# Casts moved to ScalarE at the end of attention and in the scan's carry part, with one GEMM tile between the last carry matmuls

**Trace summary.** The page is one execution under the profiler, slowest core; times in us unless marked ns, Lnnn a source line. Parts: engine busy times, 40 slices in busy tenths (PEclk is TensorE's granted clock), DMA queues, the critical chain, the costliest instruction groups (busy, mean ns, idle before and its releaser), DMA issues.

```text
span 1757.0 us, 25046 instructions
## 1 busy us (share of the span) xinstructions
PE 1565.6 (89%) x9869; PEld 1042.1 (59%) x9870; DVE 861.4 (49%) x1274; ACT 415.2 (24%) x818; POOL 482.2 (27%) x322
## 2 busy tenths in 40 slices
PE   4999998959999898888699999893999999999990
PEld 2688544748788785555578858762444444444440
DVE  2898402663436684447945863517333333333335
ACT  2432104322001123631200110025222222222221
POOL 2333201153643223333664554716000000000002
PEclk8899999979999998889889999996999999999995
DMA  9212512001221213319112412604999999999964
GB/s 324 92 48 96 144 48 84 12 1 48 96 96 48 97 49 144 135 59 333 48 48 96 168 50 97 240 29 116 377 429 428 429 429 428 429 429 429 429 253 173
DMA packets 66941, 329.95 MB, mean 188 GB/s; under 512 B 3868, under 2 KB 4236, under 8 KB 53824
## 3 DMA queue, kind: packets, MB, share of 16 engines
q1 hardware_dynamic: 58320, 292.56, 42.2%
q0 software_dynamic: 5504, 27.76, 4.6%
q10 hardware_dynamic: 3056, 8.79, 1.3%
HBM read 311.98 MB, written 17.13 MB: 187 GB/s over the span
## 4 chain that ended last, share of the span: by engine, by line
PE 75%; DVE 9%; DMA 9%; ACT 3%; issue 2%; POOL 1%; SPq 1%; ACTq 0%; DVEq 0%; POOLq 0%
PE bank L881 36%; PE bank L1220 9%; DMA arena<-in_w_exp_up_dram 6%; PE bank L1237 5%; PE bank L925 5%; PE bank L1198 4%; PE bank L957 3%; PE bank L1029 3%; PE bank L944 2%; DMA arena<-in_w_ada_dram 2%; PE bank L1227 1%; ACT arena L1434 1%; PE bank L1051 1%; PE bank L791 1%; PE bank L1132 1%
## 5 line engine op out<-in xcount | busy, mean ns | idle before, releaser
L563 POOL TENSOR_TENSOR ring_low<-arena,w_high 128x1024 fp32r<-128x1024 f32 x104 | 263.4, 2536 | 329.2 <-DVE w_high L1560 329.1
L1220 PE MATMUL bank<-arena 128*64 128x512 f32 x1056 | 234.0, 593 | 7.8 <-DMA arena<-in_w_exp_up_dram 6.3
L881 PE MATMUL bank<-hT_low,w_high 128*128 128x512 f32 x576 | 227.1, 394 | 0.0
L1560 DVE CAST w_high<-arena 128x1024 fp32r<-128x1024 f32 x104 | 95.7, 927 | 189.7 <-PE bank L881 138.7
L1220 PEld LDWEIGHTS bank<-arena 128*64 128x64 f32 x1056 | 75.1, 137 | 160.6 <-issue 146.6
L881 PE MATMUL bank<-h_high,w_high 128*128 128x512 f32 x384 | 152.0, 396 | 0.6 <-DVE arena L1785 0.6
L881 PE MATMUL bank<-h_high,ring_low 128*128 128x512 f32 x384 | 150.2, 391 | 0.0
L758 POOL DMA_DIRECT2D arena<-mod_scr x1 | 0.6, 566 | 498.9 <-ACT ms L1537 498.9
L1673 DVE SCALAR_TENSOR_TENSOR arena<-arena,vec 128x512 f32<-128x512 f32 (+1 forms) x156 | 133.5, 856 | 5.5
L1198 PEld LDWEIGHTS bank<-arena 128*128 128x128 bf16 x3264 | 103.3, 99 | 41.6 <-issue 41.6
L881 PEld LDWEIGHTS bank<-hT_low,w_high 128*128 128x128 f32 x576 | 110.1, 191 | 22.4 <-issue 0.2
(11 more groups left out here) (405 smaller groups left out, 2625.4 us busy)
## 6 DMA issues: line engine op xcount, KB each, us to landing
arena<-in_w_exp_gate_dram SPq DMA_DIRECT2D x32, 2048.0 KB, 17.2
arena<-in_w_exp_up_dram SPq DMA_DIRECT2D x32, 2048.0 KB, 19.9
arena<-in_w_exp_down_dram SPq DMA_DIRECT2D x32, 2048.0 KB, 18.3
arena<-in_w_in_dram SPq DMA_DIRECT2D x22, 2048.0 KB, 7.7
arena<-in_w_ada_dram SPq DMA_DIRECT2D x12, 2048.0 KB, 9.4
arena<-in_w_branch_dram SPq DMA_DIRECT2D x6, 2048.0 KB, 8.0
y_scr<-arena ACTq DMA_DIRECT2D x33, 256.0 KB, 7.8
arena<-a_scr POOLq DMA_DIRECT2D x4, 2048.0 KB, 9.3
```

What stands on the lines that cost most here:

```text
L563: g.tensor_tensor(raw_tile(u, ring_low), raw_tile(u), w_high[u % NHI].bitcast(f32), ALU.subtract).then_inc(w_lo, 1)
L881: ins = mm(bk(gi)[:, 0:n_tok], a[:, k, :], b, start=k + j == 0, stop=(k, j) == (KT - 1, 2))
L1220: ins = mm(bank[1 + j][at:at + BS, :], xg[:, k, :], w[:, k, :], start=k < 2, stop=k >= KT - 2)
L1560: v.tensor_copy(w_high[u % NHI], raw_tile(u)).then_inc(w_hi, 1)
```

**Timings so far.**

| what | value |
|---|---|
| time, median of 3 | 1759.5 us |
| the profiled execution: time, span | 1758.86 us, 1757.0 us |
| busy share of the span: PE, DVE, ACT, POOL | 89%, 49%, 24%, 27% |
| granted TensorE clock, whole span | 0.94 |
| granted clock 340 to 371, 371 to 389, 389 to 403 us | 1.00, 0.61, 0.77 |
| granted clock 804 to 853, 853 to 865, 865 to 870, 870 to 889 us | 0.96, 0.64, 0.52, 1.00 |
| 36 output matmuls (L957) at 358.44, ahead of the attention's last idle time | 7.81 us |
| first exponentials of head 0 (L1383) start | 280.22 us |
| eight operand subtractions on POOL (L570) from 371.20 | 11.45 us |
| weight subtraction on POOL (L563), mean of 104 | 2.54 us |
| share of the chain that ended last: PE, DVE, DMA | 75%, 9%, 9% |

**Reference program.**

```python
# mLSTM of 4 heads: in the kernel computed as attention with exponential weights
num = einsum('btsh,bshe->bthe', w * (q @ k), v) + ...
h_out = num / maximum(abs(den), exp(-m_t))
out = sigmoid(o) * rmsnorm(h_out)              # o: a projection of the input

# scan: chunk states carried forward and backward
s = dec * s + st                               # step(): one chunk after another
y = y_intra + einsum('bctgn,bcghpn,bctgh->bctghp', C, s_starts, exp(acs))
y = rmsnorm(y * silu(z))                       # ssd_out, after the skip term
# every branch: out += sigmoid(mg) * (branch @ w_branch)
```

**Change tried.** At the end of attention the eight casts of the input's high part move from VectorE to ScalarE; the four casts of o's weights move to VectorE's program ahead of attention, and their four subtractions on GpSimd ahead of its wait for the last v tile and its transfers of the maxima. In the carry part, the input's casts move to ScalarE ahead of the ten steps, their subtractions on GpSimd are spread over the steps, each chunk of y is gated when its last carry output is in, the first four mg2 weight casts move to ScalarE into slots in that order, and TensorE does mg2's first tile between the last two carry outputs.

```diff
--- before.py
+++ after.py
@@ -44,6 +44,7 @@
 WIDE = 96
 GST = 80
 N_MOD = 8
+Y_ORDER = (2, 1, 3, 0)
 Z_AT = ((0, 1, 2, 3), (4,), (5, 6), (7,))
 DT_MIN = 1e-18
 SUM_AT = 64
@@ -319,7 +320,7 @@
         ytmp = area(R0 + 21504, 2, D)
         zbuf = area(CH * NW, NC_LAT, D)
         neg_acs = area(R0 + 25600, 2, NC_ALL, SH)
-        junk = area(R0 + 18500, D)
+        junk = area(R0 + 6144, D)
         br2 = area(R0, KT, T)
         gate2 = area(R0 + 4096, KT, T)
 
@@ -492,6 +493,10 @@
         def bk(g):
             return bank[g % NB]
 
+        def hi_slot(u):
+
+            return w_high[u % NHI if u < unit_no[("mg2", 0)] else Y_ORDER[u % NHI]]
+
         def h_ready(eng, m):
 
             eng.wait_ge(act_read, read_no[place[("hN", m)]][1])
@@ -560,7 +565,7 @@
                 for m in range(lo, hi):
                     u = unit_no[(name, m)]
                     pool.wait_ge(w_hi, u + 1)
-                    g.tensor_tensor(raw_tile(u, ring_low), raw_tile(u), w_high[u % NHI].bitcast(f32), ALU.subtract).then_inc(w_lo, 1)
+                    g.tensor_tensor(raw_tile(u, ring_low), raw_tile(u), hi_slot(u).bitcast(f32), ALU.subtract).then_inc(w_lo, 1)
 
             def low_operand(n, whole, low, high, lo=0, hi=KT):
 
@@ -629,6 +634,7 @@
             pool.wait_ge(mx_ok, 1)
             pool.dma_start(m_scr, mx[0:HEADS, :, TC:]).then_inc(m_out, 16)
             pool.wait_ge(m_out, 16)
+            low_weights("o", 0, 4)
             pool.wait_ge(gemm_done, place[("v", 11)] + 1)
             for h in range(HEADS):
                 if h >= 2:
@@ -644,7 +650,7 @@
                     g.tensor_tensor(diag[d], mrow[h % 2][:, d, :].rearrange("p (i t) -> p i t", i=NC_LAT),
                                     mask[:, None, :].to_broadcast([P, NC_LAT, P]), ALU.add).then_inc(diag_ok, 1)
             low_operand(0, hT, hT_low, h_high1)
-            low_weights("o", 0, 8)
+            low_weights("o", 4, 8)
             low_weights("mg1", 0, 4)
             low_operand(1, br1, br1_low, br1_high)
             low_weights("mg1", 4, 8)
@@ -693,7 +699,8 @@
                 g.tensor_tensor(xw[:, d].rearrange("p (h e) -> p h e", h=SH),
                                 xtok[:, cc, :].rearrange("p (h e) -> p h e", h=SH),
                                 coef[:, d, cc, :, None].to_broadcast([P, SH, SP_]), ALU.mult).then_inc(xw_ok, 1)
-            low_operand(2, hT, hT_low, h_high2)
+                if n >= 2:
+                    low_operand(2, hT, hT_low, h_high2, n - 2, n - 1)
             low_weights("mg2", 0, 8)
             low_operand(3, br2, br2_low, br2_high)
             low_weights("wb2", 0, 8)
@@ -872,7 +879,7 @@
                 u, gi = unit_no[(name, m)], place[(name, m if idx is None else idx)]
                 pe.wait_ge(w_lo, u + 1)
                 freed(pe, gi)
-                w_h, w_l = w_high[u % NHI], raw_tile(u, ring_low)
+                w_h, w_l = hi_slot(u), raw_tile(u, ring_low)
                 for k in range(KT):
                     if ready is not None:
                         pe.wait_ge(h_low, ready + k + 1)
@@ -1103,9 +1110,10 @@
                              state[:, d, 256 * gq:256 * gq + 256], start=True, stop=True)
                 last_of(ins, inter_mm)
                 n_inter += 1
-
-            pe.wait_ge(op_lo, 24)
-            for m in range(4):
+                if d == 0:
+                    pe.wait_ge(op_lo, 24)
+                    tile_w3("mg2", 0, h_high2, hT_low)
+            for m in range(1, 4):
                 tile_w3("mg2", m, h_high2, hT_low)
             pe.wait_ge(ynorm, 4)
             for m in range(KT):
@@ -1397,6 +1405,10 @@
                 exps(h, 0)
                 exps(h, 1)
 
+            act.wait_ge(gemm_done, place[("S", 6 * HEADS - 1)] + 1)
+            for m in range(KT):
+                A(h_high1[:, m, :], hT[:, m, :], ACT.Copy).then_inc(op_hi, 1)
+
             act.wait_ge(av_read, 32)
             for h in range(HEADS):
                 for i in range(NC_LAT):
@@ -1447,13 +1459,18 @@
                 A(ada[:, 16 + 4 * n:20 + 4 * n, :].rearrange("p j s -> p (j s)"), src[:, 0:8], ACT.Copy).then_inc(act_read, 1)
 
             act.wait_ge(intra_mm, NC_LAT)
+            for m in range(KT):
+                A(h_high2[m], hT[:, m, :], ACT.Copy).then_inc(op_hi, 1)
             for n in range(N_MOD + 1):
                 if n < N_MOD:
                     take_row(n)
                 if n >= 1:
                     take_col(n - 1)
-            for i in range(NC_LAT):
-                act.wait_ge(yz_ok, 1 + i)
+            arrived(act, first_chunk["mg2"])
+            for n, i in enumerate(Y_ORDER):
+                u = unit_no[("mg2", n)]
+                act.wait_ge(yz_ok, n + 1)
+                A(hi_slot(u), raw_tile(u), ACT.Copy).then_inc(w_hi, 1)
                 link(A(junk, ytok[:, i, :], ACT.Square, accum_out=ms[:, i:i + 1]))
             A(ms[:, 0:NC_LAT], ms[:, 0:NC_LAT], ACT.Sqrt, scale=1.0 / D, bias=eps[:, :]).then_inc(root, 1)
             gates_of(2, gate2)
@@ -1557,7 +1574,7 @@
                 arrived(dve, first_chunk[name] + m // 4)
                 if u >= NHI:
                     dve.wait_ge(gemm_done, unit_end(u - NHI))
-                v.tensor_copy(w_high[u % NHI], raw_tile(u)).then_inc(w_hi, 1)
+                v.tensor_copy(hi_slot(u), raw_tile(u)).then_inc(w_hi, 1)
 
             def high_operand(high, whole, m):
                 whole_m, high_m = (ap[m] if isinstance(ap, list) else ap[:, m, :] for ap in (whole, high))
@@ -1755,18 +1772,14 @@
                         v.scalar_tensor_tensor(hsum[:, h, i, :], b[:, 0:HD], den[:, 1:2], hsum[:, h, i, :],
                                                ALU.mult, ALU.add).then_inc(av_read, 1)
 
+            for m in range(4):
+                high_weights("o", m)
             dve.wait_ge(em_ok, 1)
             for h in range(HEADS):
                 weights(h, 0)
                 if h >= 1:
                     outputs(h - 1, 1)
                 weights(h, 1)
-                if h == HEADS - 1:
-                    dve.wait_ge(gemm_done, place[("S", 6 * HEADS - 1)] + 1)
-                    for m in range(KT):
-                        high_operand(h_high1, hT, m)
-                    for m in range(4):
-                        high_weights("o", m)
                 outputs(h, 0)
             outputs(HEADS - 1, 1)
 
@@ -1885,12 +1898,13 @@
                 v.tensor_tensor(ytok[:, cq, :], ytok[:, cq, :], ytmp[:, 0, :], ALU.add).then_inc(inter_add, 1)
                 dve.wait_ge(inter_add, n_inter + 1)
 
+            def gated(i):
+
+                dve.wait_ge(act_read, read_no[place[("z", 7)]][1])
+                v.tensor_tensor(ytok[:, i, :], ytok[:, i, :], zbuf[:, i, :], ALU.mult).then_inc(yz_ok, 1)
+
             for n in range(10):
                 d, step = n % 2, n // 2
-                if n == 6:
-                    dve.wait_ge(gemm_done, place[("z", 7)] + 1)
-                    for m in range(KT):
-                        high_operand(h_high2, hT, m)
                 cc = ([0, 1, 2, 3, 4], [1, 0, 5, 4, 3])[d][step]
                 if step >= 2:
                     inter(d, (step - 2, 3 - (step - 2))[d])
@@ -1907,16 +1921,14 @@
                         ins = v.tensor_tensor(dst, dst, bank[4 + b][:, :], ALU.add)
                 ins.then_inc(st_ok, 1)
                 dve.wait_ge(st_ok, n + 1)
+                if n >= 8:
+                    gated(Y_ORDER[n - 8])
             for d in range(2):
                 inter(d, (3, 0)[d])
                 n_inter += 1
-            dve.wait_ge(act_read, read_no[place[("z", 7)]][1])
-            for i in range(NC_LAT):
-                v.tensor_tensor(ytok[:, i, :], ytok[:, i, :], zbuf[:, i, :], ALU.mult).then_inc(yz_ok, 1)
-
-                dve.wait_ge(yz_ok, i + 1)
-                high_weights("mg2", i)
+                gated(Y_ORDER[2 + d])
             dve.wait_ge(root, 3)
+            dve.wait_ge(yz_ok, 4)
             link(v.reciprocal(ms[:, 0:NC_LAT], ms[:, 0:NC_LAT]))
             for i in range(NC_LAT):
                 v.tensor_scalar(ytok[:, i, :], ytok[:, i, :], ms[:, i:i + 1], None, ALU.mult).then_inc(ynorm, 1)
```

**Outcome.** Run time went down by 1.6%.

The changed kernel takes 1727.1 us (median of 4 runs, 1725.24 to 1735.21) beside 1756.4 us for the kernel before; the ratio is 0.984, with an interval of 0.980 to 0.988, so about 28 us or 1.6% faster. The profiled execution has a span of 1725.4 us, 31.6 us under that of before; 2.4 us of these lie ahead of anything that the change touches (the end of the v tiles stood between 264.7 and 268.5 us in the profiles of this study, without a pattern).

The account below looks back on a forecast made before the run. Chains across engines, with TensorE waiting, were taken to set the time around the change. From 1759.5 us, minus 20, plus 12 and minus 15 gave about 1736.5 us, range 1728 to 1746.

Parts of the forecast that it names:

- the third: Carry part at the scan's end: one mg2 tile moves into TensorE's wait, three follow the last carry matmuls; minus 15 us.
- End of attention: forecast minus 20 us: Attention's end: casts off VectorE, outputs start about 370.8, 48 matmuls end at 382.3, o starts near 383, not 403.17.
- Start of attention: forecast plus 12 us: Attention's start: GpSimd's four subtractions send the maxima transfer 14 us later; first exponentials near 292, not 280.22; plus 12 us.
- A lower clock afterwards: Start of attention: TensorE idles longer and resumes at a lower clock, charged within the plus 12 us.
- strongest way to the other side: Late transfer costs 20 us as each head's next is late; tile delays last chunk as much as it saves; about 1757 us.
- Carry part: forecast minus 15 us: Scan's end: one mg2 tile fills TensorE's 8.08 us wait, three at 5.4 us follow, ending near 873 to 874, not 889.
- 2 to 4 us from VectorE's casts: Carry part: gain from the casts leaving VectorE, said to be included in the minus 15 us.

Follow-up runs that it names:

- the attention half alone: The kernel before with only the change's edits around attention (o's weights and operand casts): 1739.1 us, ratio 0.990.
- the scan half alone: The changed kernel with its attention edits undone, leaving only those in the carry part: 1740.2 us, ratio 0.992 to the kernel before.

**Why the prediction was right on the direction and short on the size.**

The prediction was 1736.5 us, 23 us under 1759.5; the ratio gives 28 us. The measured median of 1727.1 us lies just under the lower end of its range, 1728; but the kernel before also took less in this comparison (1756.4 us), and as a ratio 0.984 lies within the range, 0.982 to 0.992. All three terms were there with the right sign, and one was mis-sized; the nearness of the third owes something to luck.

**The main cause.** The kernel is faster because two waits of TensorE are gone: at attention's end it waited 18.3 us for VectorE, which cast operands and weights ahead of the outputs, and now waits 0.43; ahead of the first mg2 tile it waited 8.1 us for a gating, a weight cast and GpSimd's subtraction, and now the tile starts 0.4 us behind the matmuls ahead of it. With the attention half alone the kernel took 1739.1 us, with the scan half alone 1740.2 us, against 1755.5 us for the kernel before: ratios 0.990 and 0.992, whose product, 0.983, is the change's 0.984 within its interval.

**End of attention: forecast minus 20 us, measured minus 20.7.** The step was that with the casts gone from VectorE the outputs start at once, the 48 last matmuls take 10.4 us at the earlier rate and GpSimd is ready as they end. They took 10.67 us instead of 13.40, at a granted clock of 1.00 instead of 0.77, and GpSimd ended 2 us ahead of them. With the four weight casts back in that place and the operand's on ScalarE, the end of attention lost 8.9 us again: 6.8 us of casts and 1.7 us of matmuls at a fallen clock. So about 12 of the 20.7 us come from moving the operand casts to ScalarE, and 9 more from having the weights ready early as well.

**Start of attention: forecast plus 12 us, measured plus 8.0. This is the step that missed.** The prediction saw that GpSimd's four subtractions now stand ahead of the transfer of the maxima, and had them delay it by 14 us; measured, it went out 13.9 us later behind the end of v. It then passed all but 2 us of that on to the first exponentials. Two things took up more. First, the time from the transfer's issue to the mask shrank from 7.1 to 4.0 us: the early one ran beside a 2 MB load of weights, the late one behind it. With the transfer put first again GpSimd waited 6.4 us for it, where it waits 3.4 in the changed kernel. Second, the exponentials had not been waiting for the mask in the kernel before: the mask was done at 277.3 us and ScalarE copied scores until 280.2, so 2.8 us of delay were free. 13.9 - 3.1 - 2.8 gives the 8.0 us. A lower clock afterwards, which the prediction also charged, cost nothing: the first 36 output matmuls took 10.55 us and 10.62 before.

That this term is real and avoidable is shown by moving the four subtractions behind the masks of all heads: the kernel then took 1719.4 us, 8 us less, with GpSimd still idle for 16 us ahead of its next work. The prediction's strongest way to the other side, that each later transfer would be late as well, did not happen: from the first output matmuls to the start of projection o that kernel and the changed one take 98.1 and 98.2 us.

**Carry part: forecast minus 15 us, measured minus 17.5, of which 1.7 were given back.** The step was that one tile moves into TensorE's wait and the other three follow the last carry outputs at full clock, and 2 to 4 us from VectorE's casts were said to be in the 15. They were not: the prediction left the last carry matmuls where they had been, so the tiles alone gave its 15 to 16 us. Measured, the time from the end of the last carry matmuls to the end of the fourth tile fell from 32.5 to 18.4 us, 14.1 less (TensorE still waits 1.4 us there for GpSimd), and the time ahead fell by 3.3 us. About 1.6 of these 3.3 lie around the waits for the ada transfers and not at the casts. So the net of 15.8 us is near the forecast partly by luck, as the casts left out of the sum and the loss behind it nearly cancel.

With the tile behind both outputs the stage took 5.7 us more: TensorE idled 6.4 us, and the last eight carry matmuls took 3.75 us instead of 1.97 at a granted clock of 0.50. With the operand casts back on VectorE it took 4.5 us more, 2.8 for the casts and the rest, it seems, through VectorE operations slowed beside GpSimd's subtractions. The remaining 7 us or so were not tried by themselves. One of them comes with the attention half, since the scan half alone has this stage at 92.7 us and not 91.5. The others are put down to the early gating and ScalarE's weight casts, which is argued and not shown: they have the first tile ready ahead of the last carry output, where it had come 8.1 us behind it, and let the second start at 839.7 us, 1.4 us after the matmuls of the last carry output.

The prediction did not have the loss behind it. VectorE now casts four mg2 weights within 5 us, and GpSimd's 11.1 us of subtractions run beside the casts of the transposed y. The first three of these take 1.79 us each; in the kernel before the first took 2.02 us and the next ones 0.93 to 0.94.

In the changed kernel VectorE's gating of 128x1024 takes 1.23 us alone and 3.26 us beside a subtraction of GpSimd, and that subtraction 3.43 us where one alone takes 2.4, while VectorE's operations with one operand in PSUM take 1.29 us for the two halves either way. By the Trainium skill ("SBUF — State Buffer", section "SBUF: two separate sides") a VectorE operation in a 2-port mode, or with two SBUF inputs beside a GpSimd one that reads SBUF, and the GpSimd one exclude each other for the whole instruction; the trace agrees. By the same section of the Trainium skill ScalarE never waits on anyone for its port. The trace agrees here too: eight casts took 4.25 us on ScalarE beside GpSimd's subtractions and had taken 9.16 us on VectorE beside them.

What is not settled: in the kernel before and with the scan half alone TensorE waits once for an ada transfer (3.1 and 2.6 us), and the 16 matmuls behind take 3.4 to 3.5 us at a granted clock of 0.54 and 0.53. With the attention half in the kernel it waits twice, 1.7 us at most, and they take 1.9 us at 1.00. That accounts for part of the 4 us or so by which the attention half alone gave more than its own stages show; why the transfers land otherwise was not tried.

**What to carry to other kernels.**

Work that is "done early" on an in-order engine is put ahead of something: look up what that engine issues next, a transfer above all, and who waits for it. Four subtractions placed 70 us later in the same program gained 8 us. When an engine leaves TensorE waiting, count the fallen clock in both places, in the wait's own last matmuls and in those behind it, and put a tile whose operands are ready into the wait. Casts that run beside GpSimd's subtractions belong on ScalarE if it is idle.

**What the runs showed of the hardware.**

- A cast of 128x512 takes 0.53 us on ScalarE (eight in 4.25 us) beside a busy GpSimd, and 1.15 us on VectorE (eight in 9.16 us). VectorE alone casts 128x1024 in 0.69 us and ScalarE in 1.06, so here VectorE is the quicker one only while GpSimd is still.
- The same 512 KB transfer by GpSimd's queue kept GpSimd waiting 3.2 to 3.6 us alone and 6.3 to 6.5 us beside a 2 MB load. The Trainium skill ("DMA: Bandwidth & Descriptors", section "Queues, rings and completion order") says that each DMA engine takes turns between the queues it has work for; the longer wait beside the load agrees with that.
- After 6.4 us of idle time at the end of the scan TensorE's granted clock was 0.50 for the next 3.8 us; with a tile in that time it stayed at 1.00. Behind a single wait of 3.07 us it was 0.54 for 16 matmuls; where the wait came as 1.66 and 0.93 us with other matmuls between, it was 1.00.
